# Two-layer decoder trunk on eight cores: half of the last unit's values projected inside its own attention, a third buffer for gated outputs

## The chip, the cores and the metric

The kernel runs on all 8 cores of one Trainium2 chip. The batch has 8 sequences and each core computes one of them whole, with all weights; the cores exchange nothing. The metric is the device time in microseconds of the slowest core. "PE" is TensorE, "DVE" VectorE, "ACT" ScalarE, "POOL" GpSimd and "SP" SyncE, which here only issues transfers.

## The reference

For each sequence of 2048 tokens and width 2048 two layers are computed, each `x <- LayerNorm(ALPHA * x + (mixer(x) * silu(z)) @ w_out)`. Layer 0 is causal attention with 16 heads of 128 and a forget gate that adds a cumulative bias to the scores. Layer 1 is differential attention: 8 heads with two query/key maps of 128 each and values of 256.

```python
def fox_mixer(h, w_in, b_f, w_out):              # layer 0
    q, k, v, z, f = split(h @ w_in)
    c = cumsum(log_sigmoid(f + b_f))
    s = q @ k.T * scale + c[:, None] - c[None, :]    # causal mask
    o = softmax(s) @ v
    return (o * silu(z)) @ w_out

def diff_mixer(h, ...):                          # layer 1
    s_m = q_m @ k_m.T * scale + t5_bias              # m = 0, 1; causal mask
    a = softmax(s_0) - lam * softmax(s_1)
    o = rms_norm(a @ v) * subln_g * (1 - lambda_init)
    return (o * silu(z)) @ w_out
```

## The kernel before

**Units.** A layer's heads are worked in eight units of 256 columns: two heads in layer 0, one differential head in layer 1. For a unit u the kernel needs q, k, v and z, each from a weight tile of 2048 x 256 (1 MB in bf16) in one of three slots `W[0..2]`. Tile n = 32 * layer + 4 * u + (0 q, 1 k, 2 v, 3 z) goes into slot `wslot(n)`.

**Projection.** `proj_unit(u)` is a generator of 128 *quanta*: 32 each for q, k (`proj_fm`, four 512-column matmuls a quantum, line 480) and v, z (`proj_tm`, eight 256-column matmuls, line 502). Four quanta fill one PSUM bank, which is then emptied: q by ACT, k and v by DVE, z by a tanh on ACT (line 518) and a product on DVE (line 519). For v and z such a group covers a pair `bp` of token blocks. The bank comes from `next_pbank()`, which goes round the list `pbank["of"]`.

**Attention.** `attn_unit(u)` has 144 steps. The query blocks are taken in pairs I = 0..7, with two maps m each, and for every key block j there is a step: a score matmul (line 678), on the diagonal a mask or bias added by DVE (line 692), an exponential on ACT (lines 700 and 704), and 2 steps later (3 for u = 7) two matmuls with v (line 713). Scores use two PSUM banks in turn, in unit 7 three from step `ZEND` on. At the end of a pair the sums are normalised, in layer 1 also RMS-normalised (lines 740 to 778), multiplied by z and stored as gated outputs.

**Order.** `merge` writes out one order for all engines: after every attention step it emits as many projection quanta of the next unit as `due(i)` says, and the DMAs that `events` lists for the step. Every engine runs its list in that order. In units 0 to 5 the next unit's 128 quanta are spread over the steps, 24 of them in the first 12. In unit 6 only 96 are due (q, k, v of unit 7). Unit 7 carries what is left: 32 quanta of z, 24 in the first 12 steps and 8 up to step 42, and from step 69 on 16 quanta of output matmuls for the first two token blocks.

**Epilogue.** For each of 16 token blocks b, `epi_y` makes four groups of 16 matmuls of 512 columns (line 879), gated outputs by `w_out`; DVE adds the residual (line 886), and `epi_ln` normalises. `load_g(b)` fetches the gated outputs of block b transposed, by two DMAs on SP (lines 859 and 861), into one of two buffers `gb` in the weight slot `gslot`. The load for b + 2 is issued when block b's matmuls are in. In layer 0 the epilogue also transposes the result into the next layer's input on SP (line 936), stores it (POOL, line 932) and loads weights and the bias table for layer 1 through `hooks`.

**Lifetimes.** `ov_w` is layer 1's scratch for unit 7. The third residual buffer lies in slot 1. `L` holds layer 0's gate tables (columns 1312 to 4384) and layer 1's bias table (0 to 4096, 512 columns a head).

Of the kernel before, what the change touches and what calls it, by code (L numbers as in the profile page):

```python
# [174 lines left out]
def build_program(layers):  # L175
# [24 lines left out]
    with ExitStack() as st:  # L200
# [40 lines left out]
        ov_w = W[0][:, 0:4, :].rearrange("p k c -> p (k c)").bitcast(F32).rearrange("p (i c) -> p i c", i=2)  # L241
# [28 lines left out]
        def wslot(n):  # L270
            return n % 3 if n < 32 else (2, 1, 0)[(n - 32) % 3]
# [37 lines left out]
        def make_layer(li, Xn, Sn, resid_src, resid_reg, out_dst, out_reg, make_next):  # L309
# [241 lines left out]
            ZEND = 42  # L551
# [25 lines left out]
            def proj_quanta(u):  # L577
# [36 lines left out]
                else:  # L614
                    for qk in range(2):
                        for tc in range(4):
                            yield from proj_fm(wslot(n0 + qk), o, qk, tc)
                        after_tile(n0 + qk)
                for isz in range(2):
                    for bp in range(8):  # L620
                        yield from proj_tm(wslot(n0 + 2 + isz), o, isz, bp)
                    after_tile(n0 + 2 + isz)
# [12 lines left out]
            def attn_unit(u):  # L635
# [10 lines left out]
                if not fox and u == 7:  # L646
                    ov = ov_w
                    r_ov = lambda k0, k1: rW(0, 2 * k0, 2 * k1)
                else:
                    ov = ov_m  # L650
                    r_ov = lambda k0, k1: rng("M", 3584 + k0 * 512, 3584 + k1 * 512)
# [166 lines left out]
            def units():  # L818
# [18 lines left out]
                merge(attn_unit(6), 146, p7, due(12, 96), early(6))  # L837

                def rest():
                    yield from p7  # L840
                    for p4 in (0, 1):
                        for b in (0, 1):
# [3 lines left out]
                          ZEND + 1: (lambda: pbank.update(of=(3,)),),  # L846
                          90: (lambda: load_res(2),),
                          100: (load_lb,)}
                merge(attn_unit(7), 147, rest(), lambda i: min(2 * i, 24 + max(0, min(8, (i - 12) * 8 // (ZEND - 12)))) + max(0, min(16, (i - 64) * 16 // 76)), events)
                pbank["of"] = tuple(range(8))  # L850

            gslot = wslot(32 * li + 30)
            gb = [W[gslot][:, 8 * k:8 * k + 8, :].rearrange("p a c -> p (a c)").rearrange("p (k t) -> p k t", k=KC) for k in range(2)]
            r_gb = [rW(gslot, 8 * k, 8 * k + 8) for k in range(2)]

            def load_g(b):
                s = b % 2
                lo = 8 * s * 512
                P.dma("sp", "gb%d" % s, lambda e: e.dma_start_transpose(out=gb[s][:, GE:KC, :], in_=gd[b * 128:(b + 1) * 128, GE * 128:D]),
                      reads=rS("gd", (b // 2) * 8 + GE // 2, (b // 2) * 8 + 8), writes=[("W%d" % gslot, lo + GE * 256, lo + KC * 256)])  # L860
                P.dma("sp", "gp%d" % s, lambda e: e.dma_start(out=gb[s][:, 0:GE, :], in_=gt_d[b]),
                      reads=rS("gt_d", 0, GE), writes=[("W%d" % gslot, lo, lo + GE * 256)])
# [7 lines left out]
            def epi_y(b, p4):  # L870
                s = b % 2
# [27 lines left out]
            def epilogue(hooks={}):  # L899
# [45 lines left out]
                for b in range(NB):  # L945
# [6 lines left out]
                    if b + 2 < NB:  # L952
                        load_g(b + 2)
# [29 lines left out]
        l0.epilogue({4: load_bias, 8: load_w, 12: load_w})  # L983
# [55 lines left out]
```

How the kernel before makes its waits and increments, by code:

```python
                def body(e):  # L132
                    seen = {}
                    for o in self.q[ename]:
                        for w in o.waits:
                            if w.dkey is not None:
                                k, s, v = "d:" + w.dkey, dsem[w.dkey], w.dval
                            else:
                                k, s, v = w.eng, sem[w.eng], w.cnt
                            if seen.get(k, 0) < v:
                                e.wait_ge(s, v)
                                seen[k] = v
                        if o.fn is None:
                            continue
                        ins = o.fn(e)
                        if o.dkey is not None:
                            ins.then_inc(dsem[o.dkey], 16)
                        elif o.sig:
                            ins.then_inc(sem[ename], 1)
```

## Time and profile before

| what | value |
|---|---|
| runs shown | 3187.19 us median of 3 (3002.34 to 3239.75) |
| execution that was profiled | 3001.77 us |
| its span, slowest core (3) | 3000.2 us |
| spans of the other cores | 2983.4 to 2998.2 us |
| PE busy | 2888.7 us, 96% |
| ACT, DVE, POOL busy | 1234.6, 1118.3, 166.2 us |
| chain that ended last | PE 88%, DMA 3%, issue 3%, DVE 3%, ACT 2% |
| layer 0: units 6 and 7, epilogue | from 1021.8, 1139.2 and 1238.4 to 1463.9 us |
| layer 1: unit 7, epilogue | from 2666.0 and 2782.4 us |

Busy times are of the engines' own instructions; a matmul's end is modelled, so a busy PE can hide short waits. A wait is put down to the operation that came last by the profile. In a window PEclk is TensorE's granted clock as a share of 2.4 GHz.

### The profile page before, as it was taken

What the parts mean: (1) busy time and instruction counts of PE and PEld (TensorE: products, weight loads), DVE (VectorE), ACT (ScalarE), POOL (GpSimd) and SP (SyncE); (2) the same over time, 40 slices, a digit from 0 to 9 for tenths busy, and PEclk for the clock granted to TensorE, in tenths of its full rate; (3) what the DMA queues carried; (4) which work ended last, traced back from release to release, by engine and by line L of the source; (5) the groups of instructions that cost most, each with busy time, mean ns of one, the idle gap of its engine ahead of it and who ended that gap; (6) DMA issues with size and microseconds to landing.
All of it is one profiled execution on the core that took longest, in us unless ns stands there. A gap on an engine that the chain in (4) does not pass through costs nothing.

```text
span 3000.2 us, 62910 instructions; the slowest of 8 cores (2983.4 to 3000.2 us)
## 1 busy us (share of the span) xinstructions
PE 2888.7 (96%) x21254; PEld 1958.7 (65%) x21254; DVE 1118.3 (37%) x2916; ACT 1234.6 (41%) x3162; POOL 166.2 (6%) x332
## 2 busy tenths in 40 slices
PE   6999999999999998899999999999999999997998
PEld 2758585868676767444475858676777767585443
DVE  0222323232323233454414343434444343544555
ACT  0145454545445555533203444434343444445322
POOL 2000000000000000000000000000000000001000
PEclk8999999999999999999999999999999999999999
DMA  9421535242422235388521133332424222124454
GB/s 135 87 50 35 79 68 85 55 76 54 77 52 52 51 79 180 82 242 208 153 43 36 35 54 60 55 59 55 74 51 78 49 50 49 40 67 161 163 190 154
DMA packets 241783, 256.94 MB, mean 86 GB/s; under 512 B 161560, under 2 KB 215360, under 8 KB 222272
## 3 DMA queue, kind: packets, MB, share of 16 engines
q0 software_dynamic: 41712, 180.47, 27.2%
q1 hardware_dynamic: 195952, 70.63, 10.5%
q8 instruction: 179, 2.93, 0.4%
q10 hardware_dynamic: 3808, 1.84, 0.2%
q14 instruction: 132, 1.08, 0.1%
HBM read 256.10 MB, written 82.32 MB: 113 GB/s over the span
## 4 chain that ended last, share of the span: by engine, by line
PE 88%; DMA 3%; issue 3%; DVE 3%; ACT 2%; SPq 0%; POOL 0%; DVEq 0%; ACTq 0%; POOLq 0%
PE pb L502 29%; PE pb L480 27%; PE pb L879 13%; PE pb L713 11%; PE pb L678 8%; DMA W<-gt_d 1%; DMA W<-w_in 1%; DMA H<-x_t 1%; ACT M L700 1%; DVE pb L692 1%; ACT M L704 1%; ACT M L518 0%; DVE M L776 0%; DVE rin L749 0%; DVE M L757 0%
## 5 line engine op out<-in xcount | busy, mean ns | idle before, releaser
L502 PE MATMUL pb<-W,H 128*128 128x256 bf16 x8128 | 1031.6, 273 | 0.0
L480 PE MATMUL pb<-H,W 128*128 128x512 bf16 x4032 | 991.2, 380 | 5.6 <-DMA H<-x_t 5.6
L502 PEld LDWEIGHTS pb<-W,H 128*128 128x128 bf16 x8128 | 792.2, 98 | 88.7 <-issue 0.6
L713 PE MATMUL pb<-H,M 128*128 128x129 bf16 (+1 forms) x4352 | 704.9, 248 | 0.7 <-ACT M L700 0.4
L700 ACT ACTIVATE M<-pb,L 128x256 bf16<-128x256 f32 (+1 forms) x1152 | 501.5, 461 | 461.2 <-PE pb L678 289.3
L678 PE MATMUL pb<-H 128*128 128x256 bf16 (+1 forms) x2304 | 602.8, 267 | 59.8 <-ACT M L704 33.5
L704 ACT ACTIVATE M<-pb 128x256 bf16<-128x256 f32 (+1 forms) x1152 | 404.4, 370 | 588.3 <-PE pb L678 279.7
L480 PEld LDWEIGHTS pb<-H,W 128*128 128x128 bf16 x4032 | 388.8, 98 | 326.1 <-issue 11.2
L713 PEld LDWEIGHTS pb<-H,M 128*128 128x128 bf16 x4352 | 423.7, 98 | 189.1 <-issue 1.7
L879 PE MATMUL pb<-H,W 128*128 128x512 bf16 x2048 | 453.9, 382 | 12.9 <-DMA W<-gt_d 11.8
L879 PEld LDWEIGHTS pb<-H,W 128*128 128x128 bf16 x2048 | 200.4, 98 | 253.4 <-issue 22.5
L678 PEld LDWEIGHTS pb<-H 128*128 128x128 bf16 x2304 | 225.5, 98 | 136.3 <-issue 95.0
L519 DVE SCALAR_TENSOR_TENSOR H<-M,pb 128x512 bf16<-128x512 f32 x128 | 88.0, 688 | 355.9 <-ACT M L518 349.4
L515 DVE CAST H<-pb 128x512 bf16<-128x512 f32 x126 | 87.3, 693 | 277.9 <-PE pb L502 228.2
L692 DVE TENSOR_TENSOR pb<-pb,L 128x128 f32<-128x128 f32 (+1 forms) x368 | 120.2, 342 | 163.8 <-PE pb L678 162.0
L491 DVE CAST H<-pb 128x512 bf16<-128x512 f32 x126 | 87.1, 691 | 206.2 <-PE pb L480 192.8
L489 ACT ACTIVATE H<-pb 128x512 bf16<-128x512 f32 x126 | 74.9, 596 | 154.3 <-PE pb L480 132.5
L692 DVE TENSOR_TENSOR pb<-pb,nmask 128x128 f32<-128x128 f32 x256 | 72.1, 296 | 167.5 <-PE pb L678 166.9
L896 ACT ACTIVATE M<-E 128x512 bf16<-128x512 f32 x96 | 60.2, 627 | 135.4 <-DVE E L886 132.5
L518 ACT ACTIVATE M<-pb 128x512 f32<-128x512 f32 x128 | 76.4, 597 | 84.1 <-PE pb L502 71.3
L740 DVE RECIPROCAL rin<-pb 128x1 f32<-128x1 f32 x256 | 42.3, 165 | 171.3 <-PE pb L713 127.2
L886 DVE SCALAR_TENSOR_TENSOR E<-E,pb 128x512 f32<-128x512 f32 x96 | 64.1, 685 | 106.3 <-PE pb L879 106.0
(96 smaller groups left out, 1016.4 us busy)
## 6 DMA issues: line engine op xcount, KB each, us to landing
W<-w_in POOLq DMA_DIRECT2D x61, 1024.0 KB, 8.5
wob<-w_out POOLq DMA_DIRECT2D x8, 2048.0 KB, 22.6
H<-wob POOLq DMA_DIRECT2D x16, 1024.0 KB, 12.5
gd<-M SPq DMA_DIRECT2D x114, 128.0 KB, 1.9
gt_d<-E SPq DMA_DIRECT2D x24, 512.0 KB, 5.9
E<-x POOLq DMA_DIRECT2D x12, 1024.0 KB, 6.2
W<-gt_d SPq DMA_DIRECT2D x32, 384.0 KB, 5.5
x1d<-E POOLq DMA_DIRECT2D x12, 1024.0 KB, 4.8
```

Source lines behind the costliest of these rows:

```text
L480: ins = e.matmul(pb[bk][:, :], lhsT=W[slot][:, kc, m * 128:(m + 1) * 128], rhs=half_slice(Xn, kc, tc * 512, (tc + 1) * 512), start=(kc == ...
L491: P.op("dve", lambda e, dst=dst, bk=bk: e.tensor_copy(out=dst, in_=pb[bk][:, :]), reads=rPB(bk), writes=rd)
L502: ins = e.matmul(pb[bk][:, bb * 256:(bb + 1) * 256], lhsT=half_slice(Xn, kc, b * 128, (b + 1) * 128), rhs=W[slot][:, kc, :], start=(kc == ...
L515: P.op("dve", lambda e: e.tensor_copy(out=dst, in_=src), reads=rPB(bk), writes=o.rv(2 * bp, 2 * bp + 2))
L518: P.op("act", lambda e: e.activation(out=t, in_=pb[bk][:, :], func=AF.Tanh, scale=0.5), reads=rPB(bk), writes=r_th[bp % 2])
L519: P.op("dve", lambda e: e.scalar_tensor_tensor(out=o.z[:, 2 * bp:2 * bp + 2, :].rearrange("p b c -> p (b c)"), in0=t, scalar=1.0, in1=pb[b ...
L678: P.op("pe", lambda e: e.matmul(pb[bank][:, 0:w], lhsT=o.k[:, m, j * 128:(j + 1) * 128], rhs=o.q[:, m, q0:q0 + w], start=True, stop=True), ...
L692: P.op("dve", lambda e: e.tensor_tensor(out=pb[bank][:, 0:hi], in0=pb[bank][:, 0:hi], in1=add, op=ALU.add), reads=r_add, writes=rPB(bank))
L700: P.op("act", lambda e: e.activation(out=Pt[s][:, 0:w], in_=src, func=AF.Exp, bias=bsel[:, m, j, 2 * I:2 * I + 1], scale=SCALE), reads=rPB ...
L704: P.op("act", lambda e: e.activation(out=Pt[s][:, 0:w], in_=src, func=AF.Exp, scale=SCALE), reads=rPB(bank), writes=r_Pt(s, 0, w))
L713: P.op("pe", lambda e, k=k, out=out, rhs=rhs, i=i: e.matmul(out, lhsT=Pt[s][:, k * 128:(k + 1) * 128], rhs=rhs, start=(j == 0), stop=(j == ...
L879: ins = e.matmul(pb[bk][:, :], lhsT=gb[s][:, kc, :], rhs=half_slice(Wn, kc, p4 * 512, (p4 + 1) * 512), start=(kc == 0), stop=(kc == KC - 1))
```

## The change

1. Unit 6 carries 80 quanta of unit 7's projection, not 96: q, k and the first four groups of v. `LAST` gives the order of v and z groups of unit 7: v0 to v3, z0 to z3, v4, v5, z4, v6, z5, v7, z6, z7.
2. Unit 7 carries 64 quanta: 48 of v and z, then the 16 of output matmuls. `due` gives 20 in the first 10 steps and 44 evenly over the other 136.
3. `ZEND` is 14: three score banks from step 14. From step 10 all other groups use bank 3 alone.
4. `gb` has a third buffer, in `L`; `load_g(b + 3)` is issued where `load_g(b + 2)` was, and `load_g(2)` at step 60 of unit 7.
5. The two buffers in `W` lie in the k tile's slot of unit 7, since the v tile is now in use there; `wslot` runs 0, 1, 2 in both layers, and layer 1's scratch `ov_w` moves to `L`.
6. The third block's residual is loaded at step 112, not 90. The bias table of layer 1 is loaded after block 14 of layer 0's epilogue, not after block 4.

```diff
--- before.py
+++ after.py
@@ -238,7 +238,7 @@
         th = [M[:, 1536 + k * 1024:1536 + (k + 1) * 1024].bitcast(F32) for k in range(2)]
         r_th = [rng("M", 1536 + k * 1024, 1536 + (k + 1) * 1024) for k in range(2)]
         ov_m = M[:, 3584:4608].bitcast(F32).rearrange("p (i c) -> p i c", i=2)
-        ov_w = W[0][:, 0:4, :].rearrange("p k c -> p (k c)").bitcast(F32).rearrange("p (i c) -> p i c", i=2)
+        ov_w = L[:, 0:1024].bitcast(F32).rearrange("p (i c) -> p i c", i=2)
         gtok = [M[:, 5632 + k * 512:5632 + (k + 1) * 512].rearrange("p (i c) -> p i c", i=2) for k in range(NGT)]
         def r_gt(g, k, lo, hi): return rng("M", 5632 + g * 512 + k * 256 + lo, 5632 + g * 512 + k * 256 + hi)
         lnb = M[:, 1536:5632].bitcast(F32)
@@ -268,7 +268,7 @@
         wtile = {"next": 0}
 
         def wslot(n):
-            return n % 3 if n < 32 else (2, 1, 0)[(n - 32) % 3]
+            return n % 32 % 3
 
         FIRST = ((0, 4), (4, 8), (8, 12), (12, 14), (14, 16))
 
@@ -548,7 +548,8 @@
                          reads=rPB(4 + b), writes=o.rv(b, b + 1))
 
             NQ = 128
-            ZEND = 42
+            ZEND = 14
+            LAST = ((0, 0), (0, 1), (0, 2), (0, 3), (1, 0), (1, 1), (1, 2), (1, 3), (0, 4), (0, 5), (1, 4), (0, 6), (1, 5), (0, 7), (1, 6), (1, 7))
 
             def ones(o):
                 if fox:
@@ -616,6 +617,10 @@
                         for tc in range(4):
                             yield from proj_fm(wslot(n0 + qk), o, qk, tc)
                         after_tile(n0 + qk)
+                if u == 7:
+                    for isz, bp in LAST:
+                        yield from proj_tm(wslot(n0 + 2 + isz), o, isz, bp)
+                    return
                 for isz in range(2):
                     for bp in range(8):
                         yield from proj_tm(wslot(n0 + 2 + isz), o, isz, bp)
@@ -645,7 +650,7 @@
                             defer(71, lambda: bias_mask(1))
                 if not fox and u == 7:
                     ov = ov_w
-                    r_ov = lambda k0, k1: rW(0, 2 * k0, 2 * k1)
+                    r_ov = lambda k0, k1: rL(k0 * 512, k1 * 512)
                 else:
                     ov = ov_m
                     r_ov = lambda k0, k1: rng("M", 3584 + k0 * 512, 3584 + k1 * 512)
@@ -834,7 +839,7 @@
                 for u in range(6):
                     merge(attn_unit(u), 146, proj_unit(u + 1), due(12, NQ), early(u), NQ)
                 p7 = proj_unit(7)
-                merge(attn_unit(6), 146, p7, due(12, 96), early(6))
+                merge(attn_unit(6), 146, p7, due(12, 80), early(6))
 
                 def rest():
                     yield from p7
@@ -843,23 +848,29 @@
                             yield from epi_y(b, p4)
                 events = {0: (load_ln, lambda: load_res(0), lambda: load_res(1)),
                           17: (lambda: load_g(0), lambda: load_g(1), lambda: load_wo(0), lambda: load_wo(1), lambda: load_wo(2), lambda: load_wo(3)),
-                          ZEND + 1: (lambda: pbank.update(of=(3,)),),
-                          90: (lambda: load_res(2),),
+                          10: (lambda: pbank.update(of=(3,)),),
+                          60: (lambda: load_g(2),),
+                          112: (lambda: load_res(2),),
                           100: (load_lb,)}
-                merge(attn_unit(7), 147, rest(), lambda i: min(2 * i, 24 + max(0, min(8, (i - 12) * 8 // (ZEND - 12)))) + max(0, min(16, (i - 64) * 16 // 76)), events)
+                merge(attn_unit(7), 147, rest(), lambda i: min(64, min(2 * i, 20) + max(0, i - 10) * 44 // 136), events)
                 pbank["of"] = tuple(range(8))
 
-            gslot = wslot(32 * li + 30)
+            gslot = wslot(32 * li + 29)
+            glo = 1312 if fox else 1024
             gb = [W[gslot][:, 8 * k:8 * k + 8, :].rearrange("p a c -> p (a c)").rearrange("p (k t) -> p k t", k=KC) for k in range(2)]
-            r_gb = [rW(gslot, 8 * k, 8 * k + 8) for k in range(2)]
+            r_gb = [rW(gslot, 8 * k, 8 * k + 8) for k in range(2)] + [rL(glo, glo + 2048)]
+            gb.append(L[:, glo:glo + 2048].rearrange("p (k t) -> p k t", k=KC))
 
             def load_g(b):
-                s = b % 2
-                lo = 8 * s * 512
+                s = b % 3
+                def part(k0, k1):
+                    if s == 2:
+                        return rL(glo + k0 * 128, glo + k1 * 128)
+                    return [("W%d" % gslot, 8 * s * 512 + k0 * 256, 8 * s * 512 + k1 * 256)]
                 P.dma("sp", "gb%d" % s, lambda e: e.dma_start_transpose(out=gb[s][:, GE:KC, :], in_=gd[b * 128:(b + 1) * 128, GE * 128:D]),
-                      reads=rS("gd", (b // 2) * 8 + GE // 2, (b // 2) * 8 + 8), writes=[("W%d" % gslot, lo + GE * 256, lo + KC * 256)])
+                      reads=rS("gd", (b // 2) * 8 + GE // 2, (b // 2) * 8 + 8), writes=part(GE, KC))
                 P.dma("sp", "gp%d" % s, lambda e: e.dma_start(out=gb[s][:, 0:GE, :], in_=gt_d[b]),
-                      reads=rS("gt_d", 0, GE), writes=[("W%d" % gslot, lo, lo + GE * 256)])
+                      reads=rS("gt_d", 0, GE), writes=part(0, GE))
 
             def load_res(b):
                 s = xbuf(b)
@@ -868,7 +879,7 @@
                       reads=rd, writes=r_xr(s))
 
             def epi_y(b, p4):
-                s = b % 2
+                s = b % 3
                 xr = xres[xbuf(b)]
                 so = xbuf(b) * 16
                 bk = next_pbank()
@@ -949,8 +960,8 @@
                         for _ in epi_y(b, p4):
                             pass
                         epi_sq(b, p4)
-                    if b + 2 < NB:
-                        load_g(b + 2)
+                    if b + 3 < NB:
+                        load_g(b + 3)
                     epi_ln(b)
                     if b in hooks:
                         hooks[b]()
@@ -980,7 +991,7 @@
         l1 = make_layer(1, (1, 3), (0, 2), x1d, "x1d", y_out, None, False)
         def load_bias():
             P.dma("pool", "bl", lambda e: e.dma_start(out=L[:, 0:4096].bitcast(F32), in_=bdr), reads=rS("bdr"), writes=rL(0, 4096))
-        l0.epilogue({4: load_bias, 8: load_w, 12: load_w})
+        l0.epilogue({8: load_w, 12: load_w, 14: load_bias})
         load_w(after=[l0.x1t])
         l1.units()
         last = l1.epilogue()
```

## Rows read from the trace of the kernel before

**Rows 1.** Spans by core: core, span and mean granted TensorE clock.

```profile
core 4: 2993.3 us, clock 0.992
```

**Rows 2.** Windows, all engines: stretch, length, busy us (count) by engine, PEclk, DMA share, GB/s.

```profile
878.00:1022.00 144.00, 143.09 (x1186) 104.22 (x1185) 41.52 (x122) 72.07 (x161) 2.48 (x6) 1.00 0.25 52
...
1240.00:1465.00 225.00, 213.19 (x960) 94.94 (x958) 119.36 (x215) 80.21 (x174) 16.52 (x31) 0.97 0.81 215
...
2374.00:2533.00 159.00, 156.56 (x1184) 114.40 (x1183) 65.56 (x183) 65.74 (x192) 9.83 (x21) 1.00 0.24 48
```

**Rows 3.** Chain of waits in order of time: start us, length us, what.

```profile
1021.80 1.74 PE pb L480 x8
...
1139.21 1.76 PE pb L502 x16
...
1262.95 8.16 DMA W<-gt_d
...
1372.49 18.06 DMA W<-gt_d
...
2782.38 207.28 PE pb L879 x960
```

**Rows 4.** Windows of line 678 alone (score matmuls, one a step); columns as before.

```profile
1045.40:1139.00 93.60, 32.59 (x131) 12.76 (x131) 1.00 0.30 77
...
1162.00:1184.00 22.00, 7.89 (x32) 2.99 (x31) 1.00 0.45 145
...
1196.20:1238.30 42.10, 18.43 (x76) 7.29 (x75) 1.00 0.03 8
...
2558.00:2666.00 108.00, 34.83 (x131) 12.66 (x130) 1.00 0.26 67
...
2691.00:2723.00 32.00, 9.03 (x32) 3.37 (x32) 0.89 0.79 283
...
2737.70:2782.30 44.60, 20.14 (x76) 7.26 (x75) 1.00 0.16 57
```

**Rows 5.** Timeline, layer 0, unit 7: start, length, engine, line, operation, [idle before <-releaser].

```profile
1170.22 0.27 PE L678 MATMUL pb<-H 128*128 128x256 bf16 x1
...
1171.26 0.27 PE L678 MATMUL pb<-H 128*128 128x256 bf16 x1 [0.40 <-ACT M L700]
...
1171.37 1.03 PE L502 MATMUL pb<-W,H 128*128 128x256 bf16 x8
...
1172.50 0.60 ACT L518 ACTIVATE M<-pb 128x512 f32<-128x512 f32 x1 [0.34 <-PE pb L713]
...
1173.21 0.69 DVE L519 SCALAR_TENSOR_TENSOR H<-M,pb 128x512 bf16<-128x512 f32 x1 [1.67 <-ACT M L518]
```

**Rows 6.** Timeline, layer 1, unit 7, the longest stand of PE there.

```profile
2691.36 0.48 DVE L776 SCALAR_TENSOR_TENSOR W<-W,rin,L 128x256 f32<-128x256 f32 x1
...
2695.14 0.62 DVE L692 TENSOR_TENSOR pb<-pb,L 128x128 f32<-128x128 f32 x2
...
2696.11 0.22 PE L678 MATMUL pb<-H 128*128 128x128 bf16 x1 [3.07 <-ACT M L704]
```

**Rows 7.** Timeline of PE, layer 0, epilogue.

```profile
1238.39 27.79 PE L879 MATMUL pb<-H,W 128*128 128x512 bf16 x128 [0.97 <-DVE M L741]
...
1271.36 28.99 PE L879 MATMUL pb<-H,W 128*128 128x512 bf16 x120 [5.18 <-DMA W<-gt_d]
...
1390.80 58.36 PE L879 MATMUL pb<-H,W 128*128 128x512 bf16 x256 [5.84 <-DMA W<-gt_d]
...
1449.94 13.97 PE L879 MATMUL pb<-H,W 128*128 128x512 bf16 x64 [0.79 <-DMA W<-gt_d]
```

**Rows 8.** Timeline of core 4, layer 0, epilogue.

```profile
1264.50 0.52 SPq L861 DMA_DIRECT2D W<-gt_d  x1
...
1272.92 113.55 PE L879 MATMUL pb<-H,W 128*128 128x512 bf16 x502 [5.85 <-DVE lnst L912]
...
1387.53 69.36 PE L879 MATMUL pb<-H,W 128*128 128x512 bf16 x314 [1.06 <-DMA W<-gt_d]
```

## Prediction

> **What bounds the kernel now.** I read the spans by core first. Core 3 is the slowest of eight with 3000.2 us; core 4, which matters below, has 2993.3 [rows 1]. The execution that was profiled took 3001.77 us, 1.6 more than its span. All sums below are against that execution. Of the runs shown it stands beside the fastest (3002.34) and lies 5.8% under their median of 3187.19; the forecast is for an execution like the one profiled.
>
> Next I read the stages by window. In a full unit, which carries 128 quanta of the next unit's projection, TensorE works 143.1 of 144 us in layer 0 and 156.6 of 159 in layer 1 [rows 2]. There the sum of PE work sets the time, and only less work, or work moved to where PE idles, can help. PE idles in three places, and the change touches all three.
>
> A price for PE work comes from the chain of waits. Eight 512-column matmuls (two quanta) take 1.74 us and sixteen 256-column ones (also two) 1.76, so a quantum is 0.87 us [rows 3]. A full unit less 128 quanta leaves 144 - 111.4 = 32.6 us for attention, 0.226 us a step over 144 steps; in layer 1 it is 159 - 111.4 = 47.6, or 0.33. With these prices each stretch of units 6 and 7 can be set against its PE work; the windows on the score matmuls' line count the steps [rows 4].
> - Layer 0, unit 6 past step 12: 72 quanta over 132 steps are 0.226 + 0.475 = 0.70 us a step; it ran at 93.6/131 = 0.71. PE sets it.
> - Layer 0, unit 7, steps 12 to 42: 8 quanta, two score banks. PE work is 0.46 us a step, the pace was 22.0/32 = 0.69. Something else sets it.
> - Layer 0, unit 7, past step 69: 16 quanta, three banks: PE work 0.40, pace 42.1/76 = 0.55.
> - Layer 1, unit 6 past step 12: PE work 0.81, pace 108/131 = 0.82. Unit 7: 32 steps at 1.00, the last 76 at 0.59, where PE work is 0.56 and 0.51.
>
> What else it is, the timeline shows [rows 5]. A score matmul at 1170.22 fills one of two banks; the next one into that bank starts at 1171.26, when its exponential is done: 1.04 us. PE's own path between the two is 2 x 0.226, so a third step in a row without a quantum stalls about 0.59 us. With three banks the fourth step stalls 1.04 - 0.68 = 0.36. In layer 1 the early blocks are worse: from 2691.36 gate operations queue on DVE ahead of the masks, the exponential waits for the masks, and PE stands 3.07 us until 2696.11 [rows 6]. The granted clock of that stretch is 0.89 on the mean: after such stands part of it ran at the lower of the two levels, 1.2 in place of 2.4 GHz [rows 4].
>
> The third place is layer 0's epilogue. It took 225.5 us from 1238.39 to 1463.9 [rows 7]. Layer 1's runs without a gap, 960 matmuls in 207.28 us [rows 3]. In layer 0 PE waits 5.18, 5.84 and 0.79 us for gated-output tiles [rows 7], whose loads took 8.16 and 18.06 us from issue to landing [rows 3].
>
> **The change part by part.**
>
> *Third buffer.* The load for block b+3 goes out where that for b+2 did, so it has one block of 13.9 us (64 matmuls, [rows 7]) more. The block that waited at 1271.36 had its load issued at 1262.95; now that load sits in the place of the one before it on SP, ahead of the transpose of the normalised block, and lands before it is wanted. The 18.06 us load has 13.9 us more against a wait of 5.84. All three waits go, and with them the slow clock behind them: 225.5 - 207.8 (60 groups of 3.46) = 17.6 us on core 3. The slowest core afterwards may be another. Core 4 (2993.3) has 5.85 + 1.06 us of PE waits here [rows 8]; the first is put down to a DVE operation that frees nothing PE needs, while a tile load was issued on that core at 1264.50, 8.4 us before PE moved, about as long as core 3's took, so I read it as the same load wait. With the clock behind it core 4 gains about 9.5 and ends at 2984. The slowest core falls by **16 us**. If core 4's wait is DVE's, it is 8 to 10; if loads stay late, 0. In layer 1 no tile was waited for: nothing there. The extra tile load in unit 7 (step 60) goes to an SP queue that holds nothing else there; if it came late, it would cost no more than the 5.18 us it replaces. The third block's residual goes out at step 112, not 90, because its slot holds the gate weights until step 96; 34 steps of 0.55 are 19 us, and the longest load shown took 18.06.
>
> *The late bias load* moves from block 4 to block 14 on POOL's queue, behind two weight loads. Behind it stand the last residual store and the third weight load, which waits for the last transpose anyway. Its table is wanted only by unit 0's attention, 112 us of projection later; the new home of slots follows the same order of release as before. Cost nothing; if that cover were gone, one load of the lengths shown, 8 to 18 us [rows 3].
>
> *Unit 6.* Sixteen quanta leave: -14.0 us of PE work. Past step 12 there are now 56 over 132 steps, one in 2.36, which makes 36 gaps of two steps and 20 of three, with two score banks and PE's own work of 0.60 us a step. In layer 0 the 20 gaps of three stall 0.59 us each, 11.8: pace 0.69, the pace that the trace shows for gaps of 3.75. Gain 14.0 - 11.8 + 0.8 (loss already there) = **3 us** (0 to 14). In layer 1 PE's path is longer: with the same 1.04 the stall is 1.04 - 0.66 = 0.38, so 7.6, and 1 is lost already: gain **7** (0 to 14).
>
> *Unit 7* takes 64 quanta in place of 48: +14.0 us of work into stretches where PE had 25 us (layer 0, 99.3 us for 74.4 of work) and 26 us (layer 1, 116 for 89.4) to spare. The values are in time: pairs 4 to 7 are done by steps 9, 22, 47 and 71, their first readers are tiles 48, 70, 96 and 126. Twenty quanta run in the first 10 steps, back to back: 19.7 and 20.7 us. The other 44 come one in 3.1 steps, three score banks from step 14, which leaves one bank for all of them. Layer 0: PE work 0.226 + 0.281 = 0.51 a step; gaps of three with three banks do not stall, but diagonals do, as in the 0.55 row; I take 0.53, so 137 x 0.53 = 72.6. The single bank costs on top. After a gate group's last quantum (from 1171.37, over at 1172.24) tanh and product end at 1173.90 [rows 5]: 1.7 us, of which three steps cover 0.68. That is about 1.1 a group, four groups; for three value groups and four output groups, which DVE empties in one operation like the product (0.69, so 0.95 with the same delays), about 0.3 each: 6.5 us. With 1.2 at the end: 19.7 + 72.6 + 6.5 + 1.2 = 100, against 99.3. **+1 us** (-10 if all is filled, +8 if no stall shrinks). Layer 1: steps 10 to 42 stay on DVE's queue, 0.95 without the slow clock, 30.4; 42 to 69 carry quanta now, 0.68, 18.4; the rest 0.62 of work, bank and diagonals 0.08, 54.6. Sum 124 against 116: **+8** (-11 to +14).
>
> Against the single bank stands a rule of the Trainium skill, "PSUM — Partial Sum Buffer", Summary: rules for kernel authors: while matmuls run, read a different bank from the one they write. Taken alone it makes every one of the eleven groups wait its whole evacuation, 4 x 1.7 + 7 x 0.95 = 13.5 us a layer in place of 6.5, and the sum below would be 2999, inside the forecast's own range. No row here shows a projection group on a single bank followed so closely by the next.
>
> **Sum.** 3001.8 - 16 - 3 + 1 - 7 + 8 = **2985 us**, 0.6% under the execution profiled. The attention parts cancel; the epilogue is what remains.
>
> **The rivals.**
> - *The stalls do fill (A).* A quantum placed before a late score matmul takes up the time that PE would stand. Then units 6 and 7 go down to their PE work: 102 + 88 against 117.4 + 99.2 in layer 0 [rows 3, 7], 117 + 104 against 133 + 116 in layer 1 [rows 3, 4], at most 26 and 28 us, with the epilogue 2932. For it: layer 1's last stretch, with three banks, lost only 0.08 us a step. Against it: the pace of 0.69 with little to do. Half of it gives 2959. Chance 0.20.
> - *Slower (B).* Past step 10 a gate group's product stands in DVE's queue behind gate and mask work, over 4 us long in layer 1 [rows 6]. PE, stopped at the next quantum, can then feed no scores either. If each of the eleven groups waits 2 us or more past its cover, it costs 22 a layer, 31 more in all than I count: 3016. It turns the sum positive from 1.4 us a group (15.4 against 6.5 a layer, twice). For it: one bank, no second one to hide it. Against it: that queue forms once in a block of steps, not at every group. Chance 0.13.
> - *The epilogue keeps its waits (C).* The DMA engines were busy 0.81 of those 225 us [rows 2]; 182 us of transfers must now fit into 208. If contention only moves the wait, the gain of 16 is lost: 3001. The Trainium skill, "DMA: Bandwidth & Descriptors", Issuing engines are not separate DMA queues, says that all queues share the same 16 engines, so a buffer brings no bandwidth. Load times of 8.16 and 18.06 us for tiles of one size agree with that [rows 3]. Against it: 0.88 is still under one, and each wait is shorter than the 13.9 us given. Chance 0.12.
>
> **How the numbers follow.** The forecast has 0.55, with a range of its own of 2970 to 2999. A reaches 2932 to 2968, B 3003 to 3030, C 2992 to 3008. From 2950 to 3012 leaves out about half of A and half of B, 0.17. Two per cent, about what a measurement of this kernel can tell from no change, is 60 us: faster than 2942 only in the top of A, 0.07; slower than 3062 needs B and more, 0.03; within, 0.90.
>
> **What would show it.** In the profile afterwards: no wait of the output matmuls for tile loads in layer 0, that epilogue near 208 us; unit 6 near 114 and 126 us with waits of the score matmuls for exponentials that were not there; unit 7 near 100 and 124 us, with projection matmuls waiting for DVE's product; the granted clock of unit 7 at 1.00. The forecast is wrong if unit 6 falls by the whole 14 us (A), or if unit 7 grows by more than 15 (B), or if a tile wait is left (C).

## The result

The changed kernel takes 2985.37 us (median of 5 runs, 2983.13 to 3187.97). In some executions, before and after, the cores of one die run at a lower granted clock and longer; the median of before (3187.19) lies among these, and the ratios here compare undisturbed executions alone. The ratio to the kernel before is **0.9943 [0.9927, 0.9960]**, 0.6% less time, inside the 2% that counts as the same. The execution profiled took 2983.13 us.

Spans by core (core, span, mean granted clock): core 3 fell from 3000.2 to 2980.2 us, core 4 from 2993.3 [rows 1] to 2978.2. The slowest are now 5 and 7. The slowest core fell by 18.6 us, the mean of the eight by 12.7 (2990.9 to 2978.2): the slowest lay 9.3 us over the mean before and lies 3.4 over it now.

```profile
core 3: 2980.2 us, clock 0.996
core 4: 2978.2 us, clock 0.995
core 5: 2981.6 us, clock 0.994
core 7: 2981.6 us, clock 0.994
```

Where core 3's 20.0 us came from is read in one table for both kernels: windows of unit 6, unit 7 and the epilogue of layer 0 (stretch, length, busy us and count of PE, PEld, DVE, ACT, POOL, then PEclk, DMA share, GB/s). First the kernel before:

```profile
1021.80:1139.20 117.40, 116.83 (x931) 79.16 (x929) 36.56 (x115) 64.82 (x153) 3.35 (x7) 1.00 0.29 73
1139.20:1238.40 99.20, 83.66 (x737) 61.70 (x735) 32.71 (x117) 62.40 (x152) 4.75 (x9) 0.98 0.39 128
1238.40:1463.90 225.50, 213.69 (x961) 95.21 (x962) 118.66 (x213) 80.08 (x173) 16.52 (x31) 0.97 0.81 215
```

The changed kernel, and below the "..." units 6 and 7 of its layer 1:

```profile
1020.90:1137.40 116.50, 104.80 (x801) 66.69 (x800) 33.79 (x111) 65.56 (x153) 3.45 (x8) 1.00 0.30 73
1137.40:1239.70 102.30, 91.58 (x864) 73.43 (x864) 34.56 (x121) 62.06 (x152) 4.71 (x9) 0.98 0.42 130
1239.70:1447.00 207.30, 207.28 (x961) 93.99 (x962) 118.57 (x213) 79.97 (x173) 16.52 (x31) 1.00 0.84 226
...
2515.00:2643.00 128.00, 118.70 (x803) 75.05 (x801) 57.97 (x170) 61.35 (x185) 10.29 (x22) 1.00 0.27 67
2643.80:2762.40 118.60, 106.11 (x866) 82.57 (x865) 58.62 (x178) 58.52 (x184) 12.82 (x26) 0.99 0.34 112
```

Unit 6 of layer 0 lost 12 us of PE work and 0.9 us of time. Unit 7 grew by 3.1 us. The epilogue fell by 18.2, with PE busy without a gap and a granted clock of 1.00 in place of 0.97. In layer 1 unit 6 went from 133.2 to 128.0 us, unit 7 from 116.5 to 118.6 on this core. On the mean of the eight cores the five stages changed by -0.8, +2.6, -10.5, -5.2 and +0.8 us.

The chain of waits (start, length, what), core 7, shows the epilogue of layer 0 like that of layer 1, as one unbroken piece. The tile loads that stood in this chain before [rows 3] are gone from it:

```profile
1241.04 207.36 PE pb L890 x960
...
2763.75 207.21 PE pb L890 x960
```

What PE waits for on core 7 (engine, line, releaser: us in total, times, longest), in layer 0's unit 6, unit 7 and epilogue and in layer 1's units 6 and 7:

```profile
PE pb L683 <- ACT M L705: 10.5, 21, 0.9
PE pb L683 <- DVE M L746: 1.0, 1, 1.0
...
PE pb L502 <- DVE rin L745: 3.3, 4, 1.0
PE pb L683 <- DVE pb L697: 1.9, 1, 1.9
PE pb L683 <- ACT M L705: 1.4, 6, 0.3
PE pb L890 <- DVE H L519: 1.0, 1, 1.0
PE pb L890 <- DVE E L897: 0.9, 3, 0.3
PE pb L502 <- DVE H L515: 0.3, 1, 0.3
...
PE pb L890 <- DVE M L746: 1.8, 1, 1.8
...
PE pb L683 <- ACT M L709: 7.2, 15, 0.9
...
PE pb L683 <- ACT M L709: 8.2, 10, 2.2
PE pb L502 <- DVE rin L754: 2.2, 3, 0.8
```

The same view of unit 6 in the kernel before has no entry; its two score banks were never short, with 72 quanta on the 132 steps past step 12. Now 21 score matmuls wait for an exponential (line 705, the exponential in layer 0; 709 in layer 1). In unit 7 of layer 0 this stood on core 7 before:

```profile
PE pb L678 <- ACT M L700: 11.6, 31, 0.9
```

These waits of score matmuls for exponentials are down to 1.4 us, and the projection and output groups on their single bank wait instead, 5.5 us. The epilogue has one wait, at its start, and none for tiles.

### The profile page after: what moved, and what is told of

It reads as the page before. It is cut to its first block, busy times and chain, and to the rows that moved or that the text cites. A ratio compares the mean times of both kernels' runs of the same rounds, so it can differ in the third digit from the quotient of the medians.

```text
span 2981.6 us, 62926 instructions; the slowest of 8 cores (2973.9 to 2981.6 us)
## 1 busy us (share of the span) xinstructions
PE 2876.8 (96%) x21254; PEld 1956.2 (66%) x21254; DVE 1116.4 (37%) x2916; ACT 1236.0 (41%) x3162; POOL 166.1 (6%) x332
## 4 chain that ended last, share of the span: by engine, by line
PE 90%; issue 3%; DVE 2%; ACT 2%; DMA 2%; POOL 0%; DVEq 0%; ACTq 0%; POOLq 0%
PE pb L502 29%; PE pb L480 27%; PE pb L890 15%; PE pb L718 11%; PE pb L683 8%; DMA W<-w_in 1%; DMA H<-x_t 1%; DVE pb L697 1%; ACT M L705 1%; ACT M L709 1%; ACT M L518 0%; DVE M L781 0%; DVE rin L754 0%; DVE M L762 0%; PE pb L392 0%
## 5 line engine op out<-in xcount | busy, mean ns | idle before, releaser
L480 PE MATMUL pb<-H,W 128*128 128x512 bf16 x4032 | 990.7, 380 | 6.4 <-DMA H<-x_t 6.4
L480 PEld LDWEIGHTS pb<-H,W 128*128 128x128 bf16 x4032 | 388.6, 98 | 326.5 <-issue 11.2
L890 PE MATMUL pb<-H,W 128*128 128x512 bf16 x1408 | 311.0, 379 | 5.6 <-DVE H L519 1.9
L890 PEld LDWEIGHTS pb<-H,W 128*128 128x128 bf16 x1408 | 136.9, 98 | 165.9 <-issue 7.3
L890 PE MATMUL pb<-H,L 128*128 128x512 bf16 x640 | 139.8, 379 | 0.0
L890 PEld LDWEIGHTS pb<-H,L 128*128 128x128 bf16 x640 | 62.6, 98 | 75.5
## 6 DMA issues: line engine op xcount, KB each, us to landing
gd<-M SPq DMA_DIRECT2D x114, 128.0 KB, 1.9
```

Of the source, the lines that this page charges most:

```text
L480: ins = e.matmul(pb[bk][:, :], lhsT=W[slot][:, kc, m * 128:(m + 1) * 128], rhs=half_slice(Xn, kc, tc * 512, (tc + 1) * 512), start=(kc == ...
L890: ins = e.matmul(pb[bk][:, :], lhsT=gb[s][:, kc, :], rhs=half_slice(Wn, kc, p4 * 512, (p4 + 1) * 512), start=(kc == 0), stop=(kc == KC - 1))
```

## Experiments

Ratios are against the kernel before, measured beside each. The diffs are cut to the lines that matter, long lines to the part that changes; "..." marks lines left out. The stages are layer 0's unit 6, unit 7 and epilogue, and layer 1's units 6 and 7, in us by core. Before: 117.4, 99, 212 to 225 (mean 217.8), 133.2, 117 to 120. After: 116.6, 101 to 102, 207 to 208, 128.0, 118 to 119.

**The third buffer alone**, in the kernel before, with what it needs (its tile load at step 60, the bias load after block 14).

```diff
+                          60: (lambda: load_g(2),),
...
-                s = b % 2
+                s = b % 3
...
-                    if b + 2 < NB:
-                        load_g(b + 2)
+                    if b + 3 < NB:
+                        load_g(b + 3)
...
-        l0.epilogue({4: load_bias, 8: load_w, 12: load_w})
+        l0.epilogue({8: load_w, 12: load_w, 14: load_bias})
```

> The kernel before with the third buffer for gated outputs alone (the load of block 2 at step 60 of unit 7, the bias table after block 14); units 6 and 7 carry 96 and 48 quanta as before. Theory: the buffer is the whole gain. Layer 0's epilogue falls from 225.5 us on core 3 to 207 to 208, PE waits for no tile, units 6 and 7 stay at 117 and 99 us (layer 0), 133 and 116 (layer 1). Time 16 to 18 us under the kernel before, ratio 0.994 to 0.995. Rival: the loads share the DMA engines and the wait only moves; the epilogue stays above 215 us and the ratio is 0.997 or more, so that the changed kernel's gain comes mostly from units 6 and 7.

Measured: 0.9968 [0.9953, 0.9983], median 2990.65 us. The mechanism is as expected on every core: the epilogue takes 207.2 to 208.9 us and no tile is waited for. The gain is 10 us, not 16 to 18. On the slowest core (0) the epilogue fell by 14.4 us (223.3 to 208.9), but unit 7 of layer 1 took 120.2 us against 116.7. Its window on core 0, before and with the buffer:

```profile
2663.40:2780.10 116.70, 96.44 (x738) 69.27 (x735) 57.03 (x175) 58.67 (x184) 12.77 (x26) 0.96 0.31 109
...
2649.80:2770.00 120.20, 101.04 (x738) 71.86 (x737) 57.01 (x176) 58.76 (x184) 12.77 (x26) 0.91 0.33 111
```

The same 738 matmuls keep PE busy 4.6 us longer at a granted clock of 0.91, not 0.96, while the waits for exponentials are no longer (17.0 us against 18.1). The buffer is not needed for that: cores of the kernel before take 117 to 120 us there, down to 0.93, and with the late bias load alone, two runs further down, 116 to 120, down to 0.90.

**The split alone**: the changed kernel with two buffers again.

```diff
-                          60: (lambda: load_g(2),),
...
-                s = b % 3
+                s = b % 2
...
-                    if b + 3 < NB:
-                        load_g(b + 3)
+                    if b + 2 < NB:
+                        load_g(b + 2)
```

> The changed kernel with two buffers for gated outputs again; units 6 and 7 carry 80 and 64 quanta. Theory: the moved quanta cancel out; unit 6 at 117 and 128 us, unit 7 at 102 and 119, epilogue of layer 0 at 220 to 226 with its tile waits back, time within 5 us of the kernel before, ratio 0.998 to 1.001. Rival: the attention part carries the gain, ratio 0.995 or less.

Measured: 0.9993 [0.9981, 1.0004]. The move of the values, with the new slots that come with it, is worth nothing that shows: units 6 and 7 take the same as after. The epilogue took 207 to 219 us (mean 211.4), less than expected; but the execution profiled (2992.24 us) was the fastest of ten with a median of 2997.32, so part of that can be chance. This kernel also loads the bias table later, which led to the next one.

**The late bias load alone**, in the kernel before.

```diff
-        l0.epilogue({4: load_bias, 8: load_w, 12: load_w})
+        l0.epilogue({8: load_w, 12: load_w, 14: load_bias})
```

> The kernel before with the bias table of layer 1 loaded after block 14 of layer 0's epilogue in place of block 4, and nothing else: two buffers, the old split. The prediction costed this move at nothing. In the kernel before layer 0's epilogue took 212 to 225 us by core (mean 217.8), with the attention parts changed but two buffers 207 to 219 (mean 211.5), with three buffers 207 on every core; both of the latter have the late bias load. Theory 1 (the shift is worth nothing, the third buffer does it all): mean of the epilogue over the cores 216 to 220, ratio 0.999 to 1.001. Theory 2 (the bias load of 1 MB, issued in the stretch where the tiles came late, was part of what made them late): mean 209 to 213, ratio 0.996 to 0.999, still with waits for tiles on some cores.

Measured: 0.9989 [0.9978, 1.0000]; epilogue 208.3 to 223.2, mean 215.1. Neither expectation is met: the mean lies between, the time next to the first theory. Its slowest core (4) still waits for tiles:

```profile
PE pb L879 <- DMA W<-gt_d: 11.5, 3, 6.7
```

So the buffer is what takes the waits away; a small share of the late bias load is neither shown nor excluded.

**88 quanta in unit 6, 56 in unit 7**: half of the move taken back, so that gaps of three steps become rarer.

```diff
-  (0, 3), (1, 0), (1, 1), (1, 2), (1, 3), (0, 4), (0, 5), (1, 4)
+  (0, 3), (0, 4), (0, 5), (1, 0), (1, 1), (1, 2), (1, 3), (1, 4)
...
-                merge(attn_unit(6), 146, p7, due(12, 80), early(6))
+                merge(attn_unit(6), 146, p7, due(12, 88), early(6))
...
-  lambda i: min(64, min(2 * i, 20) + max(0, i - 10) * 44 // 136)
+  lambda i: min(56, min(2 * i, 20) + max(0, i - 10) * 36 // 136)
```

> The changed kernel with 88 quanta in unit 6 (six value groups) and 56 in unit 7. Past step 12 unit 6 then has 8 gaps of three steps where the changed kernel has 20. Theory: each gap of three costs 0.6 us in layer 0 and 0.4 in layer 1. So PE's waits for exponentials in unit 6 of layer 0 fall from 10.5 us in 21 stands to 4 to 5 us in 8 or 9, unit 6 is 115 us there (116.6 in the changed kernel) and 129 in layer 1 (128.0), and unit 7 loses work and falls from 102 to 98 to 100 and from 118.6 to 114 to 116. Time 5 to 9 us under the changed kernel, ratio to before 0.991 to 0.993. Rival (unit 6's stalls have nothing to do with the gaps, PE is short of nothing else): unit 6 grows by the 7 us of work put back, unit 7 falls by 7, same time as the changed kernel.

Measured: 0.9941 [0.9920, 0.9963]. Waits of unit 6 and of unit 7 in layer 0, core 3:

```profile
PE pb L683 <- ACT M L705: 3.6, 8, 0.7
...
PE pb L683 <- ACT M L705: 10.6, 26, 2.6
```

Unit 6 went as the gaps say: 8 stands and 113.9 us, with 7 us more work than after and 2.7 us less time. Unit 7 of layer 0 did not fall: 102.5 us with 56 quanta, 102.3 with 64 on this core. The work taken out came back as 10.6 us of waits for exponentials. In layer 1 both went as expected, to 129.2 and to 116.0 us on the mean. The ratio missed its 0.991 to 0.993.

**96 and 48**: all values in unit 6 again, with the even spread, three score banks from step 14 and the third buffer.

```diff
-                merge(attn_unit(6), 146, p7, due(12, 80), early(6))
+                merge(attn_unit(6), 146, p7, due(12, 96), early(6))
...
-  lambda i: min(64, min(2 * i, 20) + max(0, i - 10) * 44 // 136)
+  lambda i: min(48, min(2 * i, 20) + max(0, i - 10) * 28 // 136)
```

> The changed kernel with all 96 quanta of q, k and v in unit 6 as before, and the 48 of unit 7 in the new order: 20 in the first 10 steps and 28 evenly over the rest, three score banks from step 14. Theory: unit 6 back at 117.4 and 133 us without waits; unit 7 at 93 to 96 us in layer 0 (99.3 before) and 106 to 112 in layer 1 (116), because the third score bank and the even spread serve it and there is less work; time 8 to 16 us under the changed kernel, ratio to before 0.989 to 0.992: values moved into their own attention cost, the other parts of the change pay. Rival: it is the move of the values that fills unit 7; then unit 7 stays at 99 us or more in layer 0 and the time lies 10 us or more above the changed kernel.

Measured: 0.9938 [0.9917, 0.9960], level with after. Unit 6 took 117.4 us again, unit 7 100 (93 to 96 expected) and 112 to 116 in layer 1 (106 to 112 expected). In layer 0 48, 56 and 64 quanta in unit 7 take 100, 102.5 and 102.3 us: work put there costs almost nothing, and work taken away gives almost nothing. In layer 1 they take 113, 116 and 118 on the mean, so there it does give.

**A third score bank in unit 6**, the changed kernel otherwise; the projection keeps one bank there.

```diff
-  (t % 3 if u == 7 and t >= ZEND else t % 2)
+  (t % 3 if u >= 6 and t >= ZEND else t % 2)
...
-                merge(attn_unit(6), 146, p7, due(12, 80), early(6))
+                ev6 = early(6)
+                ev6[10] = (lambda: pbank.update(of=(3,)),)
+                merge(attn_unit(6), 146, p7, due(12, 80), ev6)
+                pbank["of"] = (2, 3)
```

> The changed kernel with a third score bank in unit 6 as well, from step 14; its projection groups then have bank 3 alone from step 10, as in unit 7. Theory: the 20 gaps of three in unit 6 no longer stall (10.5 us of waits for exponentials in layer 0 fall under 3), but each of its 14 later groups waits for its bank, 0.3 to 0.5 us; unit 6 goes from 116.6 to 109 to 112 us in layer 0 and from 128.0 to 121 to 124 in layer 1, the rest unchanged: 8 to 14 us under the changed kernel, ratio to before 0.989 to 0.992. Rival: one bank for the projection costs as much as two score banks do; unit 6 within 2 us of the changed kernel's.

Measured: 0.9905 [0.9889, 0.9921], unit 6 at 109.4 and 123.4 us, as expected. The waits for exponentials are gone from it; what is left is the projection's (core 3):

```profile
PE pb L480 <- DVE H L491: 1.9, 5, 0.5
PE pb L502 <- DVE H L515: 1.4, 3, 0.6
PE pb L480 <- ACT H L489: 1.3, 3, 0.7
```

That the stands of unit 6 are score matmuls short of a bank is shown by this run: the unit is 7.2 us shorter for one bank more.

**Two score banks and two for the projection in unit 7**, throughout.

```diff
-            ZEND = 14
+            ZEND = 1000
...
-                          10: (lambda: pbank.update(of=(3,)),),
```

> The changed kernel with two score banks and two projection banks all through unit 7 (no third score bank, no single bank for the projection). Theory: PE no longer waits for the projection's bank (about 5 us of waits gone in layer 0), but 40 gaps of three then stall 0.6 us each in layer 0 and 0.4 in layer 1; unit 7 goes from 102.3 to 112 to 120 us in layer 0 and from 118.5 to 124 to 132 in layer 1: 15 to 30 us above the changed kernel, ratio to before 1.000 to 1.004. Rival (the single projection bank is what unit 7 waits for): unit 7 falls by 4 to 7 us a layer, ratio 0.990 to 0.992.

Measured: 1.0060 [1.0042, 1.0078], unit 7 at 123.7 to 124.9 us in layer 0, beyond the expected 112 to 120, and at 132 to 133 in layer 1. Waits there, core 0:

```profile
PE pb L683 <- ACT M L705: 23.5, 44, 1.7
```

The second projection bank saves the 5.5 us of waits for it, and the missing score bank costs 23.5 in place of 1.4. Rival B, that the single bank makes the change slower, falls.

**Quanta of half the size**, in all units, with the same spread.

```diff
-                    for k0 in range(0, KC, 4):
+                    for k0 in range(0, KC, 2):
...
-            NQ = 128
+            NQ = 256
...
-                merge(attn_unit(6), 146, p7, due(12, 80), early(6))
+                merge(attn_unit(6), 146, p7, due(12, 160), early(6))
...
```

> The changed kernel with quanta of half the size: two matmuls of 512 columns or four of 256 at a time, twice as many, same work, same spread over the steps (80 and 64 whole quanta in units 6 and 7 as 160 and 128 halves). Unit 6 then has one half in 1.2 steps, so no step goes without one for longer than two. Theory: the stalls are a matter of how long PE goes without a quantum, so those of unit 6 vanish: 116.6 to 104 to 108 us in layer 0, 128.0 to 118 to 122 in layer 1; unit 7 gains little, 98 to 102 and 113 to 118, since the waits for its single bank stay or grow; units 0 to 5 as before. Time 15 to 28 us under the changed kernel, ratio to before 0.985 to 0.990. Rival (the stalls come from how much projection work there is beside the scores, in whatever pieces): unit 6 within 3 us of the changed kernel's, ratio about 0.994.

Measured: 0.9884 [0.9840, 0.9928], lowest 2957.92 us; of the four executions compared one took 2987.28, the others 2957.92 to 2961.62; these three alone give about 0.985. Unit 6 fell to 109.1 and 123.4, less far than expected. Unit 7 stayed at 102.5 in layer 0 and grew to 121.5 to 123 in layer 1, where 113 to 118 were expected. The largest part was not expected at all: each of units 0 to 5 became shorter with the same work, by 1.9 us in layer 0 and 1.2 in layer 1 (1061.2 against 1068.7 for the six and their first projection), some 18 of the 26 us that the mean core gained in the executions profiled. Unit 5 of layer 0, core 7, in the changed kernel and with halves, and below the "..." unit 7 with halves (columns as before):

```profile
878.30:1022.16 143.86, 142.95 (x1185) 104.09 (x1185) 41.50 (x122) 72.03 (x161) 2.36 (x5) 1.00 0.26 53
865.20:1007.17 141.97, 141.97 (x1185) 104.01 (x1184) 41.73 (x122) 73.70 (x161) 2.35 (x5) 1.00 0.26 53
...
1116.30:1218.60 102.30, 88.54 (x865) 72.38 (x863) 35.22 (x119) 64.69 (x152) 4.76 (x9) 1.00 0.40 130
```

And what PE waits for above all in unit 7:

```profile
PE pb L502 <- DVE H L519: 3.7, 2, 1.9
PE pb L502 <- DVE H L515: 2.0, 3, 0.8
PE pb L502 <- DVE rin L745: 1.9, 2, 1.2
```

The waits of scores for exponentials are down to 0.2 us there; now the projection waits for its one bank. I take it that evenly spread pieces let the next group start right behind the last one; no run tests that.

**Half quanta with two and two banks in unit 7**, the two edits above together.

> The kernel with halved quanta with two score banks and two projection banks all through unit 7. Theory: with a half quantum in every one or two steps the second score bank is mostly ready in time (stalls of 0.15 us) and no group waits for its bank; unit 7 at 96 to 101 us in layer 0 and 111 to 117 in layer 1, level with or a little under the halved kernel with three score banks; ratio to before 0.984 to 0.990. Rival: as with whole quanta two score banks are too few in unit 7, which then takes 8 us or more longer a layer than with three.

Measured: 0.9861 [0.9843, 0.9879], unit 7 at 106.3 and 122.7 us, unit 6 as in the last one. Theory (96 to 101, 111 to 117) and rival (8 us a layer over three banks) both fail. With whole quanta the third score bank was worth 22 us in layer 0, with halves 4; in layer 1 14 and under 1.

**Half quanta and a third score bank in unit 6.**

> The changed kernel with quanta of half the size and a third score bank in unit 6 as well, where the projection then has one bank. Theory (the stands left in unit 6 are score matmuls that wait for one of two banks): with halved quanta on two banks unit 6 takes 109 us in layer 0 where its PE work is 102; a half quantum of 0.43 us and two steps of 0.226 are 0.88 against 1.04, so every step after a missing quantum still stalls some 0.16 us. A third bank takes these away: unit 6 at 104 to 106 and 118 to 121 us, the time 3 to 8 us under that of the halved quanta alone, ratio 0.984 to 0.988. Rival (the single projection bank gives it back, since halved quanta fill it as fast as before): unit 6 at 108 to 111, ratio 0.988 to 0.991.

Measured: 0.9885 [0.9868, 0.9901], unit 6 at 113.1 and 128 to 130 us, 4 to 6 us longer than with halves alone. The theory fails and the rival holds, beyond its size. Unit 6, core 7:

```profile
PE pb L480 <- DVE H L491: 3.9, 6, 0.7
PE pb L480 <- ACT H L489: 2.5, 4, 0.8
```

**Half quanta and the split of the kernel before**: values in unit 6, 192 and 96 halves. Third buffer and three score banks stay.

```diff
-                merge(attn_unit(6), 146, p7, due(12, 160), early(6))
+                merge(attn_unit(6), 146, p7, due(12, 192), early(6))
...
```

> Halved quanta, third buffer, three score banks from step 14, but the values of unit 7 all projected in unit 6 as in the kernel before (96 and 48 full quanta as 192 and 96 halves). It shows what moving the values is worth once the quanta are fine. Theory 1 (unit 7 in layer 0 is bound by the chain of score matmul and exponential, unit 6 by PE work): unit 6 at 116 to 118, unit 7 still 99 to 102 in layer 0, so that the version with the values moved (109 and 102) is ahead by 5 to 9 us a layer: ratio here 0.991 to 0.994. Theory 2 (work is work, wherever it stands): unit 6 at 116 to 118, unit 7 at 93 to 97, ratio 0.987 to 0.990, level with the halved quanta of the changed kernel.

Measured: **0.9834 [0.9819, 0.9849]**, 2950.28 us, the fastest of all and 1.1% under the changed kernel. Units 6 and 7 of layer 0, core 7:

```profile
1008.70:1124.80 116.10, 115.64 (x930) 79.17 (x930) 36.95 (x115) 70.18 (x153) 3.40 (x7) 1.00 0.31 74
1124.80:1217.00 92.20, 79.89 (x736) 61.03 (x735) 32.51 (x117) 62.52 (x152) 4.75 (x9) 0.98 0.45 144
```

Theory 1 fails: unit 7 fell to 91 to 92, more than theory 2 asked. With fine quanta the values are a little better off in unit 6: 208.3 us for both units against 211.4 on this core, in layer 1 244 against 245 on the mean.

## Where the prediction was right, and which of its steps failed

The forecast of 2985 us stood against an execution of 3001.8, a ratio of 0.9944; measured was 0.9943. The sign and the size were right, and so was the mechanism of the epilogue. That the total came out to the microsecond is luck. On the mean of the cores unit 7 of layer 1 was put 7 us too dear and the other three attention parts together 6 us too cheap, and the buffer measured alone gave 6 us less than its term.

**Third buffer, 16 us forecast, 10 measured alone: the step that failed.** The waits went as said, on every core, and core 3's epilogue fell by 18.2 us where 17.6 was worked out. The step that failed is the one from the epilogue to the time of the kernel: it left every other stage of the slowest core as it stood in one execution. With 207.2 us of epilogue on each core that execution would end with core 4 at 2983.3, so there the 16 holds. The run with the buffer alone ended with core 0 at 2987.9. Its first epilogue block took 15.66 us, the later ones 13.98, at a granted clock of 0.89 in place of 1.00, and its unit 7 of layer 1 took 3.5 us more at 0.91. Over the executions compared the slowest core gained 10 us, the mean of the cores 6. In the changed kernel unit 7 of layer 1 ran at 0.99 to 1.00 on every core. Core 4's wait, read as a load's though the profile put it down to DVE, went too: its epilogue fell from 217.2 to 207.2. The cover for the bias load held: units 0 to 5 of layer 1 with their first projection take 1068.7 us before and after.

**Where the 17 us come from.** The sum had 16 from the buffer and 1 from the attention parts. By the runs, buffer alone (10) and split alone (2) come to less than both together; the intervals are too wide to say that the whole is more than its parts. By the stages of the executions profiled, the epilogue gave 10.5 us on the mean of the cores and the attention parts 2.6; the rest of the 18.6 is that the slowest core, which had the longest epilogue, moved nearer to the mean.

**Unit 6, layer 0, 3 us forecast, 0.9 measured; layer 1, 7 and 5.2.** The gaps of three are there: 20 stands of 0.59 us were forecast, 21 with 10.5 us came. The timeline (core 7) below the "..." shows one of them, those above it a step without:

```profile
1063.13 0.28 PE L718 MATMUL pb<-H,M 128*128 128x129 bf16 x2
1063.25 0.27 PE L683 MATMUL pb<-H 128*128 128x256 bf16 x1
...
1063.53 0.28 PE L718 MATMUL pb<-H,M 128*128 128x129 bf16 x2
1064.69 0.27 PE L683 MATMUL pb<-H 128*128 128x256 bf16 x1 [0.89 <-ACT M L705]
```

PE's busy time fell by 12.0 us, not 14.0. What the sum left out may stand in the same rows: ahead of a stand the two value matmuls count as busy for 0.28 us, where otherwise the next one starts 0.12 after them, so a part of each stand is booked as work. 2.0 us over 21 stands is some 0.1 us each; no run tests this reading. A wait of 1.0 us for DVE was not counted either.

**Unit 7, layer 0, +1 forecast, +3.1 measured.** The single bank's waits were right in sum: 5.5 us against 6.5. The stand of a gate group, core 3, was put at 1.1 us:

```profile
1203.76 0.69 DVE L519 SCALAR_TENSOR_TENSOR H<-M,pb 128x512 bf16<-128x512 f32 x1 [1.64 <-ACT M L518]
1204.36 0.16 DVE L745 RECIPROCAL rin<-pb 128x1 f32<-128x1 f32 x1
1204.59 1.03 PE L502 MATMUL pb<-W,H 128*128 128x256 bf16 x8 [1.02 <-DVE rin L745]
```

The releaser named is a reciprocal, which ended last; I read the product of line 519 as what frees the bank. Missed was one wait of 1.9 us for a mask of line 697. The granted clock was 0.98 on this core and three others, not the 1.00 forecast; the four cores at 1.00 take 101.1 us, not 102.4.

**Unit 7, layer 1, +8 forecast, +2.1 measured on core 3, +0.8 on the mean: the other term that failed.** Windows of the score matmuls, core 3 (columns as before):

```profile
2664.00:2690.00 26.00, 8.31 (x31) 3.08 (x30) 0.93 0.57 172
2690.00:2712.00 22.00, 8.29 (x32) 3.02 (x31) 1.00 0.83 277
2712.00:2762.40 50.40, 19.25 (x73) 7.02 (x72) 1.00 0.14 51
```

The later stretches run at the forecast pace (0.69 a step), but the one behind the gate operations took 0.84 a step, not 0.95. Stands for exponentials were 17.5 us in this unit before and 7.2 after on this core, their longest 3.1 [rows 6] and 2.2. Quanta did fill waiting time there, as rival A has it, and the mean granted clock of the whole unit rose from 0.96 before to 0.99. In layer 0 unit 7 A holds in part as well (14 us more of work for 3.1 us), in unit 6 hardly.

**Rivals.** A in full gave 2932; unit 6 with a third score bank (7 us) and with half quanta (7.5) comes a part of that way, so some of what it asked for lies in banks and piece size. B falls with the run of two and two banks. "PSUM — Partial Sum Buffer" of the Trainium skill, Summary: rules for kernel authors, asks for another bank to read than the one written; by that rule the second projection bank should have helped unit 7. Here it cost 22 us, since it was taken from the scores, and the measurement decides; in unit 6 with half quanta, where the projection lost its second bank, the trace agrees with the rule (4 us). C falls: no tile wait is left, though the DMA share rose from 0.81 to 0.84 (0.88 was counted).

**A sentence on the bound that does not hold.** In a full unit, the prediction says, only less work or work moved elsewhere can help. Half quanta took 1.9 us off such a unit with the same 1185 matmuls: 0.9 us of it had been idle, and PE's busy time fell by 1.0. What made it fall was not tried; a busy PE can hide short waits.

**Still open**: why unit 7 of layer 0 takes 100 us with 48 whole quanta while 92 are enough with 96 halves is told by the waits only in part (12.4 us for exponentials there, 5.1 here on the cores read). The late bias load's share is open too, and what sets the granted clock of layer 1's unit 7, which cost the run with the buffer alone 3.5 us.

## What to carry to other kernels

Work moved out of a bound stage gives its time back only if what stays still covers the latencies it used to hide. Count the longest run of steps without filler against the buffers of the chain it fills, and make the pieces smaller before moving them: here smaller pieces took 24 us off the profiled time with the values moved and 32 without, more than half of it in units that looked full, and the move itself gave nothing. A gain read on the core that ended last reaches the time only if no other core, and no other stage, becomes longer in its place: look at all cores, stage by stage.

## What was not expected of the hardware

- A core that began unit 6 later mostly had the longer epilogue, with one program on all. In the kernel before, the three that began at 1021.0 to 1021.6 us took 221 to 225 and the four that began before 1017 took 212 to 215; core 4 (1022.6, 217) breaks the row. With the split alone, four beginning before 1018 took 207 to 210 and four after 1020.8 211 to 219. With the late bias load alone, three beginning after 1023.6 took 216 to 223, two before 1017 208 and 213. With three buffers all take 207 to 209. The cause was not tried.
- The mean granted clock of layer 0's unit 7, of levels 1.2 and 2.4 GHz, differed between cores that ran the same program side by side: after the change it was 0.98 on cores 0, 3, 5 and 7 (102.4 us) and 1.00 on the other four (101.1). Before, it was 0.98 on five cores and 1.00 on three. With 128 halves it was 1.00 on all eight, though PE was idle for 13.8 of 102.3 us on core 7. On core 3 (0.98, whole quanta) and on core 7 (1.00, halves) the longest stand was 1.9 us alike, so the longest stand does not tell them apart; what does was not tried.
